# A deeper ring of raw weight units (24 slots for 16) and a shallower ring of split ones (6 for 8)

**Profile.** One profiled execution on the slowest core, in us unless ns is written; L12 is line 12 of the kernel. 1 busy time (PEld: TensorE's weight loads), 2 busy tenths in 40 slices (PEclk: granted clock), 3 DMA queues, 4 the chain that ended last, 5 costly groups with the idle time before them and its releaser, 6 DMA issues.

```text
span 863.3 us, 9558 instructions; the slowest of 8 cores (854.8 to 863.3 us)
## 1 busy us (share of the span) xinstructions
PE 814.3 (94%) x3583; PEld 648.2 (75%) x3583; DVE 559.4 (65%) x698; ACT 467.6 (54%) x636; POOL 7.9 (1%) x23
## 2 busy tenths in 40 slices
PE   6999999999999999979999989999999987989985
PEld 5888888888888888858888877888788766666642
DVE  5474444444442222258488688999898888689876
ACT  5442222222232222234646668888796678787755
POOL 0000000000000000010000010000000000000000
PEclk9999999999999999989999999999999998999999
DMA  8423333333333333222547677999999999989993
GB/s 226 157 89 101 99 100 94 99 93 99 93 91 108 93 104 98 97 84 84 163 159 183 227 237 252 332 333 328 341 324 340 323 341 319 341 287 315 343 316 108
DMA packets 50798, 170.94 MB, mean 198 GB/s; under 512 B 5432, under 2 KB 8760, under 8 KB 50752
## 3 DMA queue, kind: packets, MB, share of 16 engines
q1 hardware_dynamic: 50752, 170.33, 61.4%
HBM read 170.05 MB, written 0.26 MB: 197 GB/s over the span
## 4 chain that ended last, share of the span: by engine, by line
PE 76%; DMA 11%; DVE 7%; ACT 4%; issue 1%; DVEq 0%; SPq 0%; ACTq 0%
PE ps L1554 69%; DMA deep<-stream 9%; DMA raw<-stream 2%; DVE w_lo L1040 2%; DVE tail_lo L1040 2%; PE ps L1560 2%; PE ps L1849 1%; PE ps L1678 1%; ACT w_hi L638 1%; PE ps L1667 1%; ACT tail_hi L638 1%; DVE xt L1363 1%; DMA raw<-gate_up 1%; PE ps L1867 0%; ACT L925 0%
## 5 line engine op out<-in xcount | busy, mean ns | idle before, releaser
L1040 DVE TENSOR_TENSOR w_lo<-raw,w_hi 128x1024 fp32r<-128x1024 f32 (+1 forms) x98 | 115.7, 1201 | 84.7 <-ACT w_hi L638 84.4
L1554 PE MATMUL ps<-x_hi,w_hi 128*128 128x512 f32 x392 | 154.0, 393 | 8.0 <-DVE x_lo L1067 8.0
L1554 PE MATMUL ps<-x_hi,w_lo 128*128 128x512 f32 x392 | 153.4, 391 | 0.0
L1554 PE MATMUL ps<-x_lo,w_hi 128*128 128x512 f32 x392 | 153.3, 391 | 0.0
L638 ACT ACTIVATE w_hi<-raw 128x1024 fp32r<-128x1024 f32 (+1 forms) x98 | 98.9, 1034 | 76.1 <-PE ps L1554 71.7
L1040 DVE TENSOR_TENSOR w_lo<-deep,w_hi 128x1024 fp32r<-128x1024 f32 x100 | 119.9, 1221 | 19.2 <-ACT w_hi L638 18.7
L638 ACT ACTIVATE w_hi<-deep 128x1024 fp32r<-128x1024 f32 x100 | 103.5, 1056 | 27.5 <-DMA deep<-stream 21.8
L1554 PEld LDWEIGHTS ps<-x_hi,w_hi 128*128 128x128 f32 x392 | 74.1, 189 | 23.8 <-issue 8.7
L1554 PEld LDWEIGHTS ps<-x_lo,w_hi 128*128 128x128 f32 x392 | 74.2, 189 | 15.6
L1554 PEld LDWEIGHTS ps<-x_hi,w_lo 128*128 128x128 f32 x392 | 74.2, 189 | 15.2
L1120 DVE TENSOR_TENSOR tb<-ps,rs 128x512 f32<-128x512 f32 x22 | 15.2, 690 | 84.2 <-PE ps L1554 84.2
(11 more groups left out here) (266 smaller groups left out, 1329.2 us busy)
## 6 DMA issues: line engine op xcount, KB each, us to landing
deep<-stream SPq DMA_DIRECT2D x164, 512.0 KB, 17.6
raw<-stream SPq DMA_DIRECT2D x85, 512.0 KB, 11.0
raw<-gate_up SPq DMA_DIRECT2D x41, 512.0 KB, 4.5
raw<-down SPq DMA_DIRECT2D x16, 512.0 KB, 3.7
raw<-down SPq DMA_DIRECT2D x8, 384.0 KB, 3.2
gains<-gains_in SPq DMA_DIRECT2D x5, 512.0 KB, 10.7
x<-x_t SPq DMA_DIRECT2D x8, 256.0 KB, 6.9
raw<-gate_up SPq DMA_DIRECT2D x8, 192.0 KB, 6.4
```

The source lines that it names most:

```text
L1040: dve.tensor_tensor(lo[:, at, cols], src[:, cols], hi[:, at, cols].bitcast(F32), ALU.subtract).then_inc(lo_split, 1)
L1554: ins = pe.matmul(dst, lhs, rhs, start=start and n == 0, stop=stop and n == 2)
```

**Starting point.**

| | before |
|---|---|
| time, median of 3 runs | 869.74 us (868.44 to 871.1) |
| span of the profiled execution, slowest core | 863.3 us |
| spans of the eight cores | 854.8 to 863.3 us |
| TensorE busy | 814.3 us (94%) |
| VectorE busy | 559.4 us (65%) |
| ScalarE busy | 467.6 us (54%) |
| DMA, whole span | 170.94 MB, mean 198 GB/s |
| mean granted TensorE clock, dies 0 and 1 | 0.981, 0.983 |

**Task.**

```python
def swiglu(h, w_gate, w_up, w_down):
    return (jax.nn.silu(h @ w_gate) * (h @ w_up)) @ w_down

for i in range(DEPTH):                      # DEPTH = 2
    f1 = swiglu(rmsnorm(x, g[0]), ffn_w_gate[i, 0], ffn_w_up[i, 0], ffn_w_down[i, 0])
    x = x + 0.5 * rmsnorm(f1, g[1])
    hm = rmsnorm(x, g[2])
    y = mlstm_mixer(...) if i == 0 else swa_mixer(...)
    x = x + rmsnorm(y, g[3])
    f2 = swiglu(rmsnorm(x, g[4]), ffn_w_gate[i, 1], ffn_w_up[i, 1], ffn_w_down[i, 1])
    x = x + 0.5 * rmsnorm(f2, g[5])
```

**Patch.** The ring of raw units that the units behind the mLSTM layer go through gets 24 slots. Besides the twelve in `x`, `x_hi` and `x_lo` and the four of `raw`, there are two in a room shared with `rs`, `acc`, `zeros` and `u_conv`, and six in the room of the mixer's `m_k` (four) and `m_e` (two), which become the first tiles of their region. The first lap is issued in the order of `FIRST_LAP`, each slot behind the wait for its old tenant. The split ring grows from 4 to 6 in place of 8; the room of `fold` is shared with tiles of the window attention.

```diff
-DEEP = 16
-TAIL = 8
+TAIL = 6
...
+X_ROOM, X_HI_ROOM, X_LO_ROOM, SPARE, KEYS_ROOM, DECAY_ROOM, RAW_ROOM = range(7)
+FIRST_LAP = [(X_ROOM, n) for n in range(RING)]
+FIRST_LAP += [(X_HI_ROOM, 0), (X_LO_ROOM, 0), (SPARE, 0), (SPARE, 1)]
+FIRST_LAP += [(room, n) for n in range(1, RING) for room in (X_HI_ROOM, X_LO_ROOM)]
+FIRST_LAP += [(KEYS_ROOM, n) for n in range(4)] + [(DECAY_ROOM, n) for n in range(4, 6)]
+FIRST_LAP += [(RAW_ROOM, (B_DEEP + n) % RING) for n in range(RING)]
+DEEP = len(FIRST_LAP)
...
                 slot, landed, _ = slot_of(u)
...
+                if u < B_DEEP:
+                    sp.wait_ge(lo_split, u - RING + 1)
+                elif u >= B_DEEP + DEEP:
+                    if u - DEEP in WHOLE:
+                        sp.wait_ge(unit_used, u - DEEP + 1)
+                    else:
+                        sp.wait_ge(lo_split, splits_to(u - DEEP))
+                else:
+                    room, n = FIRST_LAP[u - B_DEEP]
+                    if room == X_ROOM:
                         sp.wait_ge(xt_kept, 1)
+                    elif room == X_HI_ROOM:
+                        sp.wait_ge(o_input_hi, 1)
+                        sp.wait_ge(unit_used, B_M + M_V1 + n + 1)
+                    elif room == X_LO_ROOM:
+                        sp.wait_ge(o_input_lo, 1)
+                        sp.wait_ge(unit_used, B_M + M_V1 + n + 1)
+                    elif room == SPARE:
+                        sp.wait_ge(k_conved, KT // 2)
+                    elif room == KEYS_ROOM:
+                        sp.wait_ge(s_ready, HEADS)
+                    elif room == DECAY_ROOM:
+                        sp.wait_ge(sc_done, HEADS)
                     else:
+                        sp.wait_ge(lo_split, B_DEEP - (B_DEEP - 1 - n) % RING)
...
-            for u in range(B_M, B_END):
-                if u == B_M + M_V1:
-                    for v in range(B_DEEP, B_DEEP + RING):
-                        load_unit(v, stream[v - B_M])
-                for n in range(RING):
-                    if u == (B_M + M_V1 + 2 * RING + n if n < 2 else B_F[0] - 1):
-                        for v in (B_DEEP + RING + n, B_DEEP + 2 * RING + n):
-                            load_unit(v, stream[v - B_M])
+            def load_lap(first, last):
+                for v in range(B_DEEP + first, B_DEEP + last):
+                    load_unit(v, stream[v - B_M])
+            for u in range(B_M, B_DEEP):
...
+                if u == B_M + M_V1:
+                    load_lap(0, 4)
+                if u == B_M + M_O + 3:
+                    load_lap(4, 8)
+                if u == B_M + M_O + 4:
+                    load_lap(8, 10)
+                if u == B_M + M_O + 6:
+                    load_lap(10, 12)
+                if u == B_M + M_O + 7:
+                    load_lap(12, 14)
+                load_unit(u, stream[u - B_M])
+            load_lap(14, DEEP)
+            for u in range(B_DEEP + DEEP, B_END):
...
```

More of the change, by code:

```diff
@@ L203, in build @@
         with ExitStack() as own:
-            deep = [sb("deep0", [P, RING, UNIT], F32, own)]
+            deep_x = sb("deep_x", [P, RING, UNIT], F32, own)
         ctx.enter_context(nc.sbuf_tensor("x_room", [P, KT, T], F32))
@@ L208, in build @@
         with ExitStack() as own:
-            deep.append(sb("deep1", [P, RING, UNIT], F32, own))
+            deep_x_hi = sb("deep_x_hi", [P, RING, UNIT], F32, own)
         ctx.enter_context(nc.sbuf_tensor("x_hi_room", [P, KT, T], F32))
@@ L215, in build @@
         with ExitStack() as own:
-            deep.append(sb("deep2", [P, RING, UNIT], F32, own))
+            deep_x_lo = sb("deep_x_lo", [P, RING, UNIT], F32, own)
         ctx.enter_context(nc.sbuf_tensor("x_lo_room", [P, KT, T], F32))
         raw = sb("raw", [P, RING, UNIT])
-        deep.append(raw)
         w_hi = sb("w_hi", [P, RING, UNIT], F32R)
@@ L231, in build @@
         window_mask = sb("window_mask", [P, P])
-        zeros = sb("zeros", [HEADS, T])
-        rs = sb("rs", [P, T])
-        acc = sb("acc", [P, T])
+        with ExitStack() as own:
+            rs = sb("rs", [P, T], F32, own)
+            acc = sb("acc", [P, T], F32, own)
+            zeros = sb("zeros", [HEADS, T], F32, own)
+            u_conv = sb("u_conv", [P, TAPS - 1 + T], F32, own)
+        with ExitStack() as own:
+            spare = sb("spare", [P, 2, UNIT], F32, own)
+        ctx.enter_context(nc.sbuf_tensor("spare_room", [P, 4 * T + TAPS - 1], F32))
         sq = sb("sq", [P, 2, T])
@@ L253, in build @@
             gains = sb("gains", [P, 2, D], F32, own)
-            pads = sb("pads", [HEADS, 2, T], F32, own)
             with ExitStack() as mix:
+                m_k = [sb(f"m_k{par}", [P, KT // 2, T], F32, mix) for par in range(2)]
+                m_e = sb("m_e", [P, TT, HEADS, TQ], F32, mix)
+                m_v = sb("m_v", [P, TT, HEADS, DV1], F32, mix)
                 m_q = sb("m_q", [P, KT // 2, TQ], F32, mix)
-                m_k = [sb(f"m_k{par}", [P, KT // 2, T], F32, mix) for par in range(2)]
-                m_v = sb("m_v", [P, TT, HEADS, DV1], F32, mix)
-                m_e = sb("m_e", [P, TT, HEADS, TQ], F32, mix)
                 m_sc = sb("m_sc", [P, 2, TT, TQ], F32, mix)
@@ L265, in build @@
                 m_max_lo = sb("m_max_lo", [P, TQ], F32R, mix)
+                pads = sb("pads", [HEADS, 2, T], F32, mix)
             with ExitStack() as mix:
+                deep_mix = sb("deep_mix", [P, 6, UNIT], F32, mix)
                 with ExitStack() as use:
@@ L276, in build @@
                 mix.enter_context(nc.sbuf_tensor("use_room", [P, 3, D], F32))
-                kv_tok = sb("kv_tok", [P, 2 * P], F32, mix)
-                b_q = sb("b_q", [P, KT, CHUNK], F32, mix)
-                b_k = [[sb(f"b_k{g}{par}", [P, TQ], F32, mix) for par in range(2)] for g in range(KV)]
+                with ExitStack() as use:
+                    kv_tok = sb("kv_tok", [P, 2 * P], F32, use)
+                    b_q = sb("b_q", [P, KT, CHUNK], F32, use)
+                    b_k = [[sb(f"b_k{g}{par}", [P, TQ], F32, use) for par in range(2)] for g in range(KV)]
+                with ExitStack() as use:
+                    fold = [sb(f"fold{j}", [P, WIDE], F32, use) for j in range(2)]
+                mix.enter_context(nc.sbuf_tensor("fold_room", [P, 2 * P + KT * CHUNK + 2 * KV * TQ], F32))
                 at_hi = sb("at_hi", [P, KT, TQ], F32R, mix)
                 at_lo = sb("at_lo", [P, KT, TQ], F32R, mix)
-                fold = [sb(f"fold{j}", [P, WIDE], F32, mix) for j in range(2)]
                 x_whole = sb("x_whole", [P, KT - WHOLE_K, TQ], F32, mix)
@@ L293, in build @@
         squares = sq[:, :, :].rearrange("p a (h c) -> p (a h) c", c=DV)
-        u_conv = sb("u_conv", [P, TAPS - 1 + T])
         acol = sb("acol", [P, TT * HEADS])
@@ L330, in build @@
         raw_landed = [sem(f"raw_landed{r}") for r in range(RING)]
-        deep_landed = [sem(f"deep_landed{r}") for r in range(DEEP)]
+        deep_landed = x_landed + start_landed
+        landed_before = [16] * len(deep_landed) + [0] * DEEP
+        deep_landed += [sem(f"deep_landed{r}") for r in range(len(deep_landed), DEEP)]
         out_sent = sem("out_sent")
@@ L452, in slot_of @@
             r = (u - B_DEEP) % DEEP
-            return deep[r // RING][:, r % RING, :], deep_landed[r], 16 * ((u - B_DEEP) // DEEP + 1)
+            room, n = FIRST_LAP[r]
+            home = (deep_x, deep_x_hi, deep_x_lo, spare, deep_mix, deep_mix, raw)[room]
+            return home[:, n, :], deep_landed[r], landed_before[r] + 16 * ((u - B_DEEP) // DEEP + 1)
         def weights(u):
@@ L504, in load_unit @@
                 slot, landed, _ = slot_of(u)
[L505 to L509, removed]
-                        sp.wait_ge(xt_kept, 1)
-                    else:
[L512 to L519, removed]
+                if u < B_DEEP:
[8 more added lines that the diff above has]
+                    if room == X_ROOM:
+                        sp.wait_ge(xt_kept, 1)
+                    elif room == X_HI_ROOM:
[10 more added lines that the diff above has]
+                        sp.wait_ge(sc_done, HEADS)
+                    else:
+                        sp.wait_ge(lo_split, B_DEEP - (B_DEEP - 1 - n) % RING)
                 sp.dma_start(slot[:, 0:src.shape[-1]], src).then_inc(landed, 16)
```

**After the run.** Change in run time: -1.5%.

The changed kernel takes 857.26 us (857.17 to 859.2, 4 executions) where the kernel before took 869.51 us (868.44 to 871.1, 4 executions). The ratio is 0.9849, with a 95% interval of 0.9826 to 0.9873. The slowest core's span is 857.5 us in its trace, and the eight spans lie between 850.3 and 857.5 us, where those of before lay between 854.8 and 863.3 us.

A forecast was written before the change was run, and what follows sets the result against it. The prediction took the weight stream to bound the kernel from 560 us on, with VectorE next. It summed -4 us (before 720), -8 us (last FFN) and +2 us (split ring) to -10 us: 860 us, 852 to 867 eight times in ten.

The forecast's parts named there:

- Bound by the stream: From 560 us on, the weight stream was taken to be the limit, with DMA engines 99 to 100% busy at 318 to 336 GB/s.
- how much would come early: While the mLSTM layer runs, eight more units, 4.19 MB, would be fetched, taking 12.7 us off the saturated stretch.
- the dip at 760 to 780 us: At 760 to 780 us, 24 slots would close the fall to 268 GB/s, worth 1.2 MB or 3.8 us.
- a last transfer about 16 us earlier: Near the kernel's end, the final weight transfer could end about 16 us sooner, though not all would reach the end.
- room for 4.9 MB: At 330 GB/s, 440 to 460 us could carry 4.9 MB more, and 500 to 560 us another 3.6 MB.
- The starvation before 720 us: Over some 60 us up to 720 us, TensorE's idling like that at 680 to 700 us would give back about 4 us.
- The last FFN: VectorE's idle time in and around 820 to 840 us would give about 8 us, until its splits and folds limit.
- The split ring of 6: Two splits fewer ready at the last FFN's start would cost 2.4 us, next to nothing at earlier boundaries.
- The strongest way to slower: TensorE waits for VectorE after every boundary: about 14 us lost against 10 gained, 874 us; slower at all given 0.06.
- The sum: Over the whole kernel, -4 - 8 + 2 = -10 us, so 860 us.

**Why the kernel became faster, and what the prediction had wrong.**

**The main cause.** The kernel is 1.5% faster in the first measurement (857.26 us for 869.51 us) because the stream of weights, which the DMA engines carry at 320 to 336 GB/s without a pause between 520 and 820 us, now has 24 raw slots to run ahead in, and so has more units on the chip when the last FFN starts. It takes two things: bytes brought early, while the mLSTM layer leaves the stream idle, and room to keep them through the window attention, where the stream of the ring of 16 stood still for part of 760 to 780 us. Three kernels with the new ring and order of loads, but held to 16 units ahead for a part of the way, show it. The bytes are those that core 0 and core 1 moved from 420 us on in one execution, averaged, and the time is that of the same two cores, the median of several.

| kernel | MB by 560 us | MB by 740 us | MB by 780 us | cores 0 and 1, us |
|---|---|---|---|---|
| before | 32.1 | 91.8 | 104.5 | 861.2 |
| held to 16 throughout | 32.1 | 92.1 | 103.5 | 863.8 |
| held to 16 up to the window attention | 32.0 | 91.8 | 105.1 | 860.9 |
| held to 16 from the window attention on | 35.2 | 94.9 | 104.0 | 861.4 |
| changed | 35.6 | 95.1 | 108.2 | 853.9 |

Only the kernel with both is well ahead at 780 us, when the last FFN starts (by 3.7 MB), and only it is faster. By the slowest core, the kernel held to 16 throughout took 872.33 us (1.0064 of the time before) and the one held to 16 up to the window attention 865.9 us (0.9989). That each half nets nothing has one more reason: the new order of loads alone costs time, as the first of them shows. Against that kernel the room in the second half is worth 6.4 us of the slowest core's time, and the early bytes alone some 2 us on cores 0 and 1, within the spread of its four executions. The two together gave these cores 9.9 us.

**Bound by the stream.** The prediction said that from 560 us on the stream is the limit. That was right for the kernel before, and the last transfer on the chain of waits ended 11.5 us earlier (835.9 us for 847.5 us). In the changed kernel it no longer holds throughout. From 654 to 712 us the chain of the kernel before ran almost wholly through three transfers; after the change TensorE's products alone make it up there, 16.7 us for 72 of them, and on core 7 one transfer is left, of 19.69 us at 816 us. The Trainium skill, "DMA: Bandwidth & Descriptors", in its section "Where 436 GB/s comes from", puts the limit of HBM for one core at about 358 GB/s. The trace's 320 to 336 GB/s, with all eight cores reading, lies 6 to 11% below that, and the measured rate is the one that the sum went by.

**The step that missed: how much would come early.** The prediction counted 12.7 us for eight units, 4.19 MB, fetched while the mLSTM layer runs, and 3.8 us for the dip at 760 to 780 us, together a last transfer about 16 us earlier. Up to 560 us only 2.9 MB more had been moved on core 7, which is 8.8 us at 330 GB/s. The dip did close (326 GB/s for 268), which is 3.5 us. Together that is 12.3 us, and 11.5 us were measured. What the prediction left out is that the first term needs the depth a second time, further on: with all the early bytes, but a lead of 16 behind the window, core 0's stream idled for a quarter of 740 to 780 us and its lead of 3.1 MB shrank to 0.2 MB. The dip of the kernel before looks like the same effect on a smaller scale, a ring that had filled up. With 24 slots all the way, as built, the two terms did add.

**Bytes brought early, at a price.** The prediction had seen room for 4.9 MB in 440 to 460 us and for 3.6 MB in 500 to 560 us. The change used neither in full: the rooms of keys and decays wait for the last scores, so their six loads were issued only at 504.68 us, and 500 to 520 us carried 203 GB/s where it had carried 240. The units that were issued among the mLSTM layer's own loads stood ahead of these in the queue. One raw unit took 9.08 us to land, and the layer ended 3.6 us later (520.4 us for 516.8 us). This term was missing from the sum. It is not harmless: with four of those loads moved behind the layer's own, cores 0 and 1 took 850.6 us in place of 853.9 us (in an earlier group 852.3 us in place of 854.5 us), although they had moved less by 780 us, 107.5 MB for 108.2 MB. A reason that fits is that in the changed kernel the two FFNs behind the layer run at the pace of TensorE's products and no longer of the stream, so that TensorE's time lost in the mLSTM layer is not made up there.

**The starvation before 720 us.** The prediction gave 4 us for what TensorE idles while units are late, up to 720 us. (The 1.74 us idle in 20 us on which it rests would be 5.2 us over its 60 us.) The end of the second of the three FFNs did come 3.8 us earlier (the last `h_tok` of its kind at 710.3 us for 714.1 us), but as 7.3 us won in two FFNs less the 3.6 us or so of the stall. That this number came out is luck.

**The last FFN.** The prediction gave it 8 us, until VectorE is the limit. Measured were 4.3 us, from its last turn of `xt` to its last `h_tok` (79.5 us for 83.8 us). The size was off; it was taken from idle time in one stretch. That VectorE is the limit is not shown: it is busy for 18.7 and 18.3 of 20 us at 780:800 and 800:820, but TensorE for 19.6 and 19.7. VectorE does come in at the end, where six of its splits follow the last transfer on the chain in place of three. The split's 1221 ns, on which this rests, is unchanged; the Trainium skill, "VectorE: DVE Perf Modes", in its section on the TRN2 errata, gives (N + 151) / 0.96 ns for an addition of two float32 tensors, which is 1224 ns for 1024 columns, and the trace agrees within 3 ns for this subtraction. In core 7's last 17 us the granted clock was 0.66, and its last eight products took 3.77 us in place of 2.10; the span there is 5.8 us shorter, not 7.5 as at the last `h_tok`.

**The split ring of 6.** The prediction charged 2 us for two splits fewer at the start of the last FFN. With this change alone, in the kernel with 16 raw slots, it took 866.84 us against 866.24 us: within 0.3%, no cost that was measured. The strongest way to slower that the prediction named was TensorE waiting for VectorE after every boundary, for about 14 us. (Its working, 2.4 us at four boundaries plus as much within the chunks, gives 12 or 19 us, as one reads it.) It did not happen there. In the changed kernel TensorE's waits for `w_lo` and `tail_lo` behind 522 us come to 3.5 us on core 7, where they came to 5.5 us before.

**The sum.** It said 10 us off, at 860 us, and 12.3 us were measured. That it came so near is partly luck, as its parts came out otherwise: the split ring alone cost 0 and not 2, the last FFN gave about 4 and not 8, the stall took 3.6 that was not in it, and what was won before the window was 7.3 us in gross, not 4. The 12.3 us themselves are uncertain. The spans in the two traces differ by only 5.8 us, cores 0 and 1 gained 7.3 and 6.4 us in the two last groups of runs, and the changed kernel with one raw load put ahead of two loads of the lap took 858.62 us where the kernel before took 866.24 us beside it, 7.6 us less. In the first measurement the changed kernel took 1.7 us more than its longest span, as all later executions did (1.6 to 1.8 us); the kernel before took at least 5.1 us more than the 863.3 us of its traced span. So its traced execution was faster than those timed, or something outside the span cost them time; which, is not settled. A gain of 6 to 8 us, 0.7 to 1%, is what the later comparisons agree on.

**What to carry to other kernels.**

A prefetch ring is worth what it holds at the start of the stage that starves, so follow the lead from where it is won to where it is spent: any place between at which the ring stands full (a dip of the stream while another stage runs) throws away what was won ahead of it. Deepen the ring across that place, and count as brought early only what the free slots and their waits let through. Once the stream no longer starves the engine behind it, early bytes pay less and that engine's own stalls count. And loads for later, put among the loads of now in one queue, delay them: check each one's landing against the engine that needs the next raw unit, and leave those behind that make it late.

**What the runs showed of the hardware.**

A transfer of 0.524 MB landed in 4.1 us in the first FFN (the page's median for `raw<-gate_up`). Issued 2 us behind two units for later and another raw unit, on the same queue, one took 9.08 us, and in the saturated part they took 18 to 19 us (medians of 18.2 to 18.8 us for the rooms of the ring).

TensorE's granted clock differed among the cores of one chip in one execution. In the trace of the changed kernel in which cores 2 to 7 were granted a mean of 0.94, cores 0 and 1 were granted 0.99, and their spans were 850.2 and 853.5 us, where those of the others were 870.3 to 878.1 us. In that group the kernel's time was 880.95 us, set by the slower cores, and the kernel before took 880.5 us, while cores 0 and 1 were 6.4 us faster with the change. No experiment stands behind that difference.
